# Three fixed experts and a strided visiting order in a mixture-of-experts layer

## The diff under test

Expert 2 is visited third, whatever its size, and its load no longer waits for the plan: the first pieces of gate and up are split, so that the two gate pieces go out right behind expert 1's weights, and the two up pieces and the down matrix once the second block's rows have landed (`x_got1`). The last two stores of rows move from SyncE's queue to ScalarE's. The other 29 experts are ordered by size, largest first, and seat n takes the one of rank 3 + (18 n + 5) mod 29. A memset for each seat holds the rank; two VectorE operations that computed the old order go. Three small tiles are placed elsewhere, out of slot 2.

```diff
+FIXED, STRIDE, SHIFT = 3, 18, 5
+SEATED = [*range(FIXED), *(FIXED + (STRIDE * n + SHIFT) % (NE - FIXED) for n in range(NE - FIXED))]
...
-        rank_s = nc.alloc_sbuf_tensor_at("rank_s", [P, NCOL], F32, offset=moe_small)
+        rank_s = nc.alloc_sbuf_tensor_at("rank_s", [P, NCOL], F32, offset=wr_at + 4 * XR * DP + 2432)
...
                 for n, q in STAGES[stage]:
-                    c = slice(PIECE * q, PIECE * q + PIECE)
-                    src = io["w_moe"][bass.ds(e, 1), n, :, c].rearrange("a p c -> (a p) c")
-                    sp.dma_start(we[slot][n][:, c], src).then_inc(s(f"we_in{slot}{stage}"), 16)
+                    load_piece(e, slot, n, q, stage)
+
+            def load_piece(e, slot, n, q, stage):
+                c = slice(PIECE * q, PIECE * q + PIECE)
+                src = io["w_moe"][bass.ds(e, 1), n, :, c].rearrange("a p c -> (a p) c")
+                sp.dma_start(we[slot][n][:, c], src).then_inc(s(f"we_in{slot}{stage}"), 16)
...
             load_stage(0, 0, 2)
-            load_stage(1, 1, 0)
-            put_rows(NTL - 2)
-            put_rows(NTL - 1)
-            load_stage(1, 1, 1)
-            load_stage(1, 1, 2)
+            for stage in range(3):
+                load_stage(1, 1, stage)
+            for q in range(2):
+                load_piece(2, 2, 0, q, q)
+            sp.wait_ge(s("h_done"), NTL)
+            sp.wait_ge(s("x_got1"), 16)
+            for q in range(2):
+                load_piece(2, 2, 1, q, q)
+            load_stage(2, 2, 2)
             sp.wait_ge(s("plan"), 3)
-            sp.wait_ge(s("listed"), 8)
-            third_e = expert_at(2)
-            for stage in range(3):
-                load_stage(third_e, 2, stage)
...
             route_exp(2)
+            for t in range(NTL - 2, NTL):
+                act.wait_ge(s("h_done"), t + 1)
+                act.dma_start(h_rows[P * t:P * t + rows_of(t), :], hkeep[0:rows_of(t), t, :]).then_inc(s("rows_out"), 16)
             act.preload_act_table_set(SILU_SET)
...
-                    link(dve.tensor_scalar(x[:], i, -float(1 << 16), float(2 << 16), ALU.mult, ALU.add))
+                    link(dve.tensor_scalar(x[:], i, -float(1 << 16), float(3 << 16), ALU.mult, ALU.add))
...
-                link(dve.tensor_scalar(seat[:], iota[:, 0:NE], -1.0, NE - 0.5, ALU.mult, ALU.add))
-                dve.memset(seat[:, 0:1], NE + 0.5)
+                for e in range(NE):
+                    dve.memset(seat[:, e:e + 1], 2.0 * SEATED[e])
...
-            link(dve.tensor_scalar(spot[0:NE, :], rank2[0:NE, :], -(NE + 0.5), None, ALU.add))
-            link(dve.scalar_tensor_tensor(out=spot[0:NE, :], in0=spot[0:NE, :], scalar=-1.0, in1=spot[0:NE, :], op0=ALU.mult,
-                                          op1=ALU.max))
             for k, x in enumerate((cnt_c, const[:, K_TOK:K_TOK + 1])):
-                last = dve.tensor_scalar(seated[:, k, :], seat[0:NE, :], spot[0:NE, :], x[0:NE, :], ALU.is_equal, ALU.mult)
+                last = dve.tensor_scalar(seated[:, k, :], seat[0:NE, :], rank2[0:NE, :], x[0:NE, :], ALU.is_equal, ALU.mult)
```

More of the change, by code:

```diff
@@ L436, in build @@
         by_seat = r.take("by_seat", [P, NE + 1])
-        key_c, cnt_c, rank2, spot = (r.take(n, [P, 1]) for n in ("key_c", "cnt_c", "rank2", "spot"))
+        key_c, cnt_c, rank2 = (r.take(n, [P, 1]) for n in ("key_c", "cnt_c", "rank2"))
         assert r.at <= moe_small - NTL * D * 4
@@ L444, in build @@
         assert r.at <= work
-        rank_s = nc.alloc_sbuf_tensor_at("rank_s", [P, NCOL], F32, offset=moe_small)
-        rank_f = nc.alloc_sbuf_tensor_at("rank_f", [P, NCOL], F32, offset=moe_small + third + 2048)
-        rank_i = nc.alloc_sbuf_tensor_at("rank_i", [P, NCOL], I32, offset=moe_small + third)
+        rank_s = nc.alloc_sbuf_tensor_at("rank_s", [P, NCOL], F32, offset=wr_at + 4 * XR * DP + 2432)
+        rank_f = nc.alloc_sbuf_tensor_at("rank_f", [P, NCOL], F32, offset=wr_at + 4 * XR * DP + 1216)
+        rank_i = nc.alloc_sbuf_tensor_at("rank_i", [P, NCOL], I32, offset=wr_at + 4 * XR * DP)
         g2, b2 = (nc.alloc_sbuf_tensor_at(n, [P, D], F32, offset=work + 2 * third + 4096 * k)
```

## What the kernel has to compute

```python
g_sel = jnp.argmax(g_logits, axis=-1)
top_v, top_i = lax.top_k(e_logits[rows_t, g_sel], TOP_K)
gate = (jax.nn.softmax(top_v, axis=-1) * g_prob).reshape(-1)
expert = (g_sel[:, None] * EXPERTS_PER_GROUP + top_i).reshape(-1)
...
def expert_block(a):
    xblk, e = a
    return (jax.nn.silu(xblk @ lp['w_gate'][e]) * (xblk @ lp['w_up'][e])) @ lp['w_down'][e]
...
return jax.ops.segment_sum(yb[dest] * w_s[:, None].astype(yb.dtype), tok_s, num_segments=n_tok)
```

## The kernel as it stood

| | us |
|---|---|
| time, median of 3 (lowest, highest) | 1462.98 (1462.08, 1464.95) |
| the profiled execution's own time | 1460.74 |
| its span | 1458.9 |
| PE busy | 1380.0 (95%) |
| PEld busy | 1059.1 (73%) |
| DVE busy | 634.0 (43%) |
| ACT busy | 386.9 (27%) |
| POOL busy | 336.9 (23%) |
| chain that ended last: PE / DVE / DMA | 83% / 5% / 5% |

### Profiler output for the unedited kernel

One profiled execution on the slowest core, in us unless ns is written; L12 is line 12 of the kernel. 1 busy time (PEld: TensorE's weight loads), 2 busy tenths in 40 slices (PEclk: granted clock), 3 DMA queues, 4 the chain that ended last, 5 costly groups with the idle time before them and its releaser, 6 DMA issues.

```text
span 1458.9 us, 36753 instructions
## 1 busy us (share of the span) xinstructions
PE 1380.0 (95%) x14384; PEld 1059.1 (73%) x14385; DVE 634.0 (43%) x1455; ACT 386.9 (27%) x808; POOL 336.9 (23%) x660
## 2 busy tenths in 40 slices
PE   7989999989999999999999958999999999988898
PEld 7979999979899989999988834555555555544443
DVE  3556666646555555365554972111111111111128
ACT  4123444344444444341122112111111111100004
POOL 0000000000000000000034325555555555543321
PEclk9999999999999999999999969999999999988999
DMA  6421111051111111155323567999999999999967
GB/s 225 98 63 30 30 30 30 16 187 60 55 55 60 41 60 55 42 193 206 129 60 87 177 253 290 421 380 383 387 396 386 387 390 381 424 424 423 424 246 295
DMA packets 61651, 301.90 MB, mean 207 GB/s; under 512 B 10408, under 2 KB 17256, under 8 KB 34912
## 3 DMA queue, kind: packets, MB, share of 16 engines
q1 hardware_dynamic: 52592, 280.68, 49.5%
q0 software_dynamic: 8016, 17.33, 3.2%
q10 hardware_dynamic: 960, 2.75, 0.8%
HBM read 269.87 MB, written 32.67 MB: 207 GB/s over the span
## 4 chain that ended last, share of the span: by engine, by line
PE 83%; DVE 5%; DMA 5%; SPq 3%; issue 2%; ACT 1%; POOL 0%; ACTq 0%; DVEq 0%
PE ps L1170 18%; PE ps L1181 9%; PE ps L937 5%; PE ps L668 5%; PE ps L669 5%; PE ps L670 5%; PE ps L938 4%; PE ps L939 4%; DMA we<-w_moe 4%; PE ps L866 3%; SPq L579 2%; PE ps L830 2%; PE ps L989 2%; PE ps L990 2%; PE ps L991 2%
## 5 line engine op out<-in xcount | busy, mean ns | idle before, releaser
L1170 PE MATMUL ps<-we,xb 128*32 128x256 f32 x5312 | 329.4, 389 | 33.6 <-DMA we<-w_moe 21.8
L1170 PEld LDWEIGHTS ps<-we,xb 128*32 128x32 f32 x5312 | 165.0, 111 | 159.3 <-issue 46.5
L2154 DVE COPY hb<-ps 128x128 f32<-128x128 f32 x83 | 24.2, 292 | 341.9 <-PE ps L1149 341.9
L1181 PE MATMUL ps<-we,hb 128*32 128x256 f32 x2656 | 161.0, 383 | 0.4 <-DVE hb L2154 0.4
L668 PE MATMUL ps<-xT_hi,win_hi 128*128 128x358 f32 (+1 forms) x432 | 145.1, 336 | 8.1 <-DVE win_lo L1623 8.1
L669 PE MATMUL ps<-xT_lo,win_hi 128*128 128x358 f32 (+1 forms) x432 | 142.3, 330 | 0.0
L670 PE MATMUL ps<-xT_hi,win_lo 128*128 128x358 f32 (+1 forms) x432 | 141.9, 328 | 0.0
L937 PE MATMUL ps<-xT_hi,wgate_hi 128*128 128x352 f32 x384 | 133.5, 348 | 5.2 <-DVE wgate_lo L1788 3.2
L1181 PEld LDWEIGHTS ps<-we,hb 128*32 128x32 f32 x2656 | 87.5, 112 | 59.8 <-issue 4.0
L938 PE MATMUL ps<-xT_lo,wgate_hi 128*128 128x352 f32 x384 | 124.4, 324 | 0.0
L939 PE MATMUL ps<-xT_hi,wgate_lo 128*128 128x352 f32 x384 | 124.3, 324 | 0.0
(11 more groups left out here) (404 smaller groups left out, 2462.5 us busy)
## 6 DMA issues: line engine op xcount, KB each, us to landing
we<-w_moe SPq DMA_DIRECT2D x192, 1024.0 KB, 17.6
win_raw<-w_u SPq DMA_DIRECT2D x18, 512.0 KB, 3.6
gates<-sgt SPq DMA_DIRECT2D x48, 176.0 KB, 1.8
back<-gates SPq DMA_DIRECT2D x8, 1056.0 KB, 6.1
wgate_raw<-w_mix SPq DMA_DIRECT2D x16, 512.0 KB, 3.7
yg<-y_rows SPq DMA_DIRECT2D x8, 1024.0 KB, 9.6
xT_raw<-xT SPq DMA_DIRECT2D x8, 536.0 KB, 8.2
kvb<-U SPq DMA_DIRECT2D x1, 4224.0 KB, 16.6
```

Source lines behind the costliest of these rows:

```text
L1170: last = pe.matmul(ps[rows_at(c), GU, 0:2 * QF], xb[:, k % XCH, rows_at(k // XCH)], w[:, :, QF * (c % 2):QF * (c % 2) + QF], start=k == 0, ...
L1181: last = pe.matmul(ps[rows_at(c), YBK, 0:DP], hb[:, k % HCH, rows_at(k // HCH)], we[slot][2][:, D * k + DP * c:D * k + DP * c + DP], start ...
```

## A guess before measuring

The prediction took the DMA engines' weight stream to bound the expert stage: 8 us at the start plus 14 us in the middle, 22 us, of which 20 were taken. Forecast 1443 us, 8 times in 10 within 1432 to 1455.

## On the chip

New time over old: 0.9859, so faster.

| | before | after |
|---|---|---|
| time, median (lowest, highest), us | 1462.53 (1461.15, 1464.95) | 1441.66 (1441.57, 1443.60) |
| the profiled execution's own time, us | 1460.74 | 1443.60 |
| its span, us | 1458.9 | 1441.8 |
| gate and up matmuls waited for weights, us | 21.8 | 10.6 |

The kernel is 20.9 us faster: ratio 0.9859, 95% interval 0.9844 to 0.9875. Executions of one kernel lie up to 4 us apart.

The account below looks back on a forecast made before the run.

Parts of the forecast that it names:

- The mechanism forecast: Expert stage: transfers wait for free slots in 1200:1240 while TensorE is busy; the last 120 us are bound by the weights.
- The start: Around 847 to 885 us: about 5 us of transfer moved forward and 3 us gained at the start, 8 us.
- The middle: Middle of the expert stage: the stride spreads large and small experts evenly; 6% of some 240 us is 14 us.
- TensorE's waits: Gate and up matmuls of the expert stage: nearly all of their 21.8 us of waiting for weights should go.
- The 31 us that TensorE would allow: Last three windows of the stage: 19 us of idle time and 12 us of faster matmuls could go.
- The way to a slower end: Early weights hold back last rows' stores and first two gathers 5 us, small experts starve TensorE: 1468 us; slower 0.07.
- the sum of 22 us: Stream of expert weights: ends about 22 us sooner, from 8 us at the start and 14 us in the middle.
- the cap at 20: Stream of expert weights: with some slots still freed late, 20 of the 22 us are taken.

## Review

### Why the prediction was right, and which of its terms were not

The main cause of the 20.9 us is the order of the experts. The changed kernel took 1441.66 us against 1462.53. With only the strided order, and the third expert's weights loaded as late as before, it took 1440.10 us against 1461.19 (ratio 0.9865, 0.9847 to 0.9883); with everything but the order it took 1459.76 (0.9994, 0.9983 to 1.0004). The order works through the stream of weights alone: with half of each weight piece left out, so that transfers never bind, old and new order differ by 0.7 us between TensorE's second block and the closing sum (one execution each), against 18.6 us with all weights.

The mechanism forecast was that the old order makes the weights wait for slots while TensorE is busy with large experts, and TensorE wait for weights at the end among experts of two blocks. That held. In the three windows from 1240 to 1360 us the kernel before was busy 38.76, 33.86 and 33.43 us of 40; the changed one 33.63, 39.25 and 39.23. The same turns run in the other direction, with the light end in front, moved the starvation to the front (31.0 us of waits for weights) and took 1468.70 us. So it is evenness along the whole stream that counts, not the end.

Point by point:

- The start, forecast at 8 us (5 us of transfers moved forward and 3 us sooner): worth nothing. This is the step that failed. It took a lead of the stream for a gain at its end, though the same forecast had the stream waiting for slots in the middle. The DMA share rose from 0.59 to 0.77 in 860:880, but with three slots the loader then ran into slots still in use: the share in 940:960 fell to 0.66, and was 0.91 when the early load was taken back. By the rate of the transfers, 3 to 5 us were won ahead of 900 us and 5 missed behind it.
- The middle, forecast at 14 us from a DMA share 6% under full over 240 us: right in sum. The last weights that TensorE waits for landed 12.7 us sooner in the changed kernel and 14.9 us sooner with the order alone. The share was too mild a measure, though, and not all of the loss went: in 1000:1240 the kernel before moved 391 GB/s where 423 is full, a miss of 18 us, of which 8 stayed (408 GB/s), so 10 us came from there; with the order alone 4 us more came from 900:1000 (392 to 410 GB/s).
- The end of the last expert: missing from the forecast. The time also hangs on what TensorE does behind the last weights. The old order's last expert had two blocks, 14.5 us to the closing sum; the new one's has one, 10.0 us: 4.5 us. Putting a two-block expert last in the new order cost 4 to 5 us (1445.48 us) and brought the 14.5 us back. Part of both is the clock. The 14.5 us had a stretch at the lower clock in them (0.57 granted in 1398:1402), and the 10.0 us a longer one (0.50 in 1385:1389); where the clock stayed full, two blocks took 12.8 us (everything but the order) and one 7.6 us (the order alone), 5.2 us for the block.
- TensorE's waits, of which nearly all of 21.8 us were to go: 10.6 us stayed. They stand in two places, 5.6 us between 1261 and 1271 and 5.0 us between 1377 and 1384, the first right behind four experts of 1, 3, 1 and 1 blocks, the second at the last of four such experts. Six blocks are 35 us of TensorE at 5.8 us each; the weights of four experts, 6.29 MB each, take 59 us at 423 GB/s. So the stride left light stretches of its own. Ahead of the first one the weights also waited for slots behind large experts (DMA share 0.91 and 0.95 in 1120:1200): while the one of seven blocks ran, from 1100 to 1141 us, SyncE issued no load from 1108.7 to 1139.6. That kept the stream from having more of a lead; how much of the hole in 1240:1280 either makes wasn't tested. The 31 us that TensorE would allow was sound: with halved weights the old order took 1431.40 us, 29.8 us less than the 1461.19 of the kernel before in the same comparison.
- The way to a slower end, rows held back by the early weights, didn't come: TensorE's first block started at 877.2 us before and 878.6 us after, and between 876.5 and 880.9 in the other profiled kernels, in no relation to the early load.

The forecast of 20 us was met (20.9 between the medians, 17.2 between the two profiled executions) with two errors that partly cancelled: 8 us at the start that were nothing, and 4.5 us at the end that were missing. Of the sum of 22 us that leaves 18.5, and the cap at 20, taken for slots freed late, hid most of the rest. The mechanism in the middle was foreseen; that the number came out this close was partly luck.

In the full windows the DMA engines moved 422 to 424 GB/s, nine tenths of it weights read from HBM, at a DMA share of 1.01 or 1.02. The Trainium skill, page "DMA: Bandwidth & Descriptors", section "Bandwidth", reports 425 GB/s for a 16 MB load by one core, and the trace agrees. The same page, in "Where 436 GB/s comes from", has the HBM side bind HBM to SBUF transfers at about 358 GB/s; with one core at work, 422 to 424 GB/s were measured here.

### What to carry to other kernels

Where a stream of equal transfers feeds unequal pieces of work through a few buffers, order the pieces so that every stretch of a few buffers holds about the average work; sorting them and stepping through the sorted list with a stride came nearer to it here, and large and small in turns does not when the largest pairs all come first. Then add up the work of every such stretch: this stride still left two with 6 blocks where the average of four experts is 10.4, and all the waits that were left stood there. A head start of the stream is worth something only if no buffer limit behind it eats the lead: look for a rate of transfer under the full one later on. And put a small piece last, since its work lies bare behind the last transfer.

### What the runs showed of the hardware

A wait for weights can cost more than its length. Two waits of TensorE in the changed kernel's timeline (start us, length us, idle before):

```profile
1265.40 3.64 PE L1175 MATMUL ps<-we,xb 128*32 128x256 f32 x32 [4.06 <-DMA we<-w_moe]
...
1379.02 1.93 PE L1175 MATMUL ps<-we,xb 128*32 128x256 f32 x32 [1.75 <-DMA we<-w_moe]
```

The same 32 matmuls took 3.64 us behind 4.06 us of idleness and 1.93 us behind 1.75 us, a ratio of 1.9, close to that of the clock's two levels, 2.4 and 1.2 GHz. The windows around them show the granted clock at 0.50 and at 1.00:

```profile
1265.00:1269.00 4.00, 3.60 (x32) 1.39 (x32) 0.00 (x0) 0.00 (x0) 0.00 (x0) 0.50 1.03 423
1379.00:1381.00 2.00, 1.93 (x32) 1.11 (x32) 0.00 (x0) 0.00 (x0) 0.98 (x2) 1.00 1.02 430
```

It was 0.66 in 1263:1265, while TensorE stood idle, and 1.00 again in 1275:1277. The Trainium skill, page "TensorE: Matmul & The Clock Gate", section "What's actually happening", says that the throttled state is the default and that activity releases it; around the first wait the trace agrees, with the clock falling in idleness and back behind it. The last wait, of 3.2 us in front of 1384.15, was followed by 0.50 in 1385:1389, and so the changed kernel's way to the closing sum is 10.0 us, where it is 7.6 us with the order alone at the full clock.
